# Decay gates of a gated linear attention: exponentials one step ahead, logarithms apart from them

**Trace summary.** The page is one execution under the profiler, slowest core; times in us unless marked ns, Lnnn a source line. Parts: engine busy times, 40 slices in busy tenths (PEclk is TensorE's granted clock), DMA queues, the critical chain, the costliest instruction groups (busy, mean ns, idle before and its releaser), DMA issues.

```text
span 1975.0 us, 32960 instructions
## 1 busy us (share of the span) xinstructions
PE 1837.9 (93%) x13225; PEld 1649.7 (84%) x13225; DVE 1021.1 (52%) x1376; ACT 830.2 (42%) x1211; POOL 112.8 (6%) x165
## 2 busy tenths in 40 slices
PE   6999999898999999998999998958999999999993
PEld 4888999897998999997889998947878878878872
DVE  4366554735322322335665537445576576586584
ACT  3336525323221122224365353235466465475472
POOL 1000010000101010000000100010000000000002
PEclk8999999999999999998999999988999999999995
DMA  9822234225766663224222342129577587587574
GB/s 378 337 101 86 98 137 189 86 86 190 236 231 221 237 232 122 76 85 150 68 86 87 132 183 88 53 88 364 188 296 281 184 319 272 181 326 266 184 287 140
DMA packets 96887, 362.91 MB, mean 184 GB/s; under 512 B 12196, under 2 KB 12228, under 8 KB 94976
## 3 DMA queue, kind: packets, MB, share of 16 engines
q1 hardware_dynamic: 65968, 241.07, 34.1%
q0 software_dynamic: 30800, 120.14, 17.0%
HBM read 310.80 MB, written 50.36 MB: 183 GB/s over the span
## 4 chain that ended last, share of the span: by engine, by line
PE 82%; DVE 5%; DMA 5%; ACT 4%; issue 1%; SPq 1%; POOL 0%; POOLq 0%; DVEq 0%; ACTq 0%
PE ps L626 47%; PE ps L740 16%; PE ps L758 9%; PE ps L780 2%; DMA xs<-slots 2%; PE ps L662 1%; DMA slots<-Yo_large 1%; DMA first_ada<-weights 1%; DVE mf L1882 1%; SPq L446 1%; PE ps L720 1%; PE ps L893 1%; PE ps L905 1%; PE ps L1015 1%; PE ps L700 1%
## 5 line engine op out<-in xcount | busy, mean ns | idle before, releaser
L626 PE MATMUL ps<-Hh,wh 128*128 128x260 f32 x2080 | 607.3, 292 | 22.7 <-DVE Hl L1806 17.2
L626 PE MATMUL ps<-Hl,wh 128*128 128x260 f32 x2080 | 593.7, 285 | 0.0
L626 PE MATMUL ps<-Hh,wl 128*128 128x260 f32 x2080 | 592.9, 285 | 0.0
L626 PEld LDWEIGHTS ps<-Hh,wh 128*128 128x128 f32 x2080 | 398.1, 191 | 42.6 <-issue 41.4
L626 PEld LDWEIGHTS ps<-Hl,wh 128*128 128x128 f32 x2080 | 397.9, 191 | 0.6
L626 PEld LDWEIGHTS ps<-Hh,wl 128*128 128x128 f32 x2080 | 398.0, 191 | 0.0
L1566 DVE TENSOR_TENSOR wl<-raw,wh 128x1024 fp32r<-128x1024 f32 x168 | 205.5, 1223 | 335.1 <-ACT wh L1200 334.6
L1200 ACT ACTIVATE wh<-raw 128x1024 fp32r<-128x1024 f32 x168 | 177.0, 1054 | 231.4 <-PE ps L626 228.7
L740 PE MATMUL ps<-further,XE 128*128 128x512 f32 (+1 forms) x840 | 189.8, 379 | 0.0
L740 PE MATMUL ps<-wh,XE 128*128 128x512 f32 (+1 forms) x592 | 182.7, 381 | 6.2 <-DVE XE L1680 6.2
L740 PEld LDWEIGHTS ps<-further,XE 128*128 128x128 f32 x840 | 147.2, 189 | 29.3
(11 more groups left out here) (370 smaller groups left out, 2679.3 us busy)
## 6 DMA issues: line engine op xcount, KB each, us to landing
raw<-weights SPq DMA_DIRECT2D x243, 512.0 KB, 3.4
more<-weights SPq DMA_DIRECT2D x192, 512.0 KB, 5.4
ada<-weights POOLq DMA_DIRECT2D x16, 1536.0 KB, 7.6
slots<-nothing POOLq DMA_DIRECT2D x28, 704.0 KB, 11.8
first_ada<-weights POOLq DMA_DIRECT2D x8, 2048.0 KB, 12.5
gates<-stage POOLq DMA_DIRECT2D x32, 260.0 KB, 2.8
first_ada<-weights SPq DMA_DIRECT2D x16, 512.0 KB, 16.1
g<-gates POOLq DMA_DIRECT2D x2, 3120.0 KB, 11.8
```

The lines of the kernel that those rows point to most:

```text
L626: mm = pe.matmul(out, w, v[:, cols], start=first and q == 0, stop=last and q == 2)
```

**Starting point.**

- time, median of 3 (lowest to highest): 1976.36 us (1974.95 to 1978.6)
- the profiled execution: time, span: 1976.56 us, 1975.0 us
- TensorE busy: 1837.9 us, 93%
- TensorE weight load busy: 1649.7 us, 84%
- VectorE busy: 1021.1 us, 52%
- ScalarE busy: 830.2 us, 42%
- GpSimd busy: 112.8 us, 6%
- chain that ended last, by engine: PE 82%, DVE 5%, DMA 5%, ACT 4%

**Computes.**

```python
def _mixer(h, w_in, ..., wa2, ba, ...):
    z = h @ w_in
    qa, ka, va, qb_, kb_, vb_, ga, rb, gate_a, gate_b = jnp.split(z, _split_points(), axis=-1)
    ...
    log_a = (jax.nn.log_sigmoid((ga @ wa2 + ba).astype(jnp.float32)) / GATE_TAU).reshape(b, s, GLA_HEADS, GLA_DK)
    ...
        a_out = _swa_prompt(q, k, v, sinks)
        g_out, S = _gla_chunked(gq, gk, gv, log_a, S0)
```

**Modification.** The absolute values and exponentials of the gates move from the end of step 12 into step 11, behind that step's weight split and in front of the eviction of its product. The two logarithms stay in step 12, but now stand behind the copy of the attention weights and in front of the softmax exponentials of that step. The other engines' programs keep their order.

```diff
                 s0, j0 = base["w1", l], jobs["w1", l]
 
+                def decay_exps():
+                    act.wait_ge(sem("dlg_made"), upto("dlg_made", l, 1))
+                    link(act.activation(lab[:], las[:], ACT.Abs))
+                    link(act.activation(lab[:], lab[:], ACT.Exp, scale=-1.0))
+                    act.wait_ge(sem("plg_made"), upto("plg_made", l, 1))
+                    link(act.activation(lt[:], la[:], ACT.Abs))
+                    link(act.activation(lt[:], lt[:], ACT.Exp, scale=-1.0))
+
                 def w1_tile(k):
                     if l == 0 and 0 < k <= 8 and k % 2 == 0:
                         first_row(1 + k // 2)
                     split_high(base["w1", l], k)
+                    if k == 11:
+                        decay_exps()
                     if 13 <= k:
                         weights_copied(k - 11, 1)
                     p = take(jobs["w1", l], k)
@@
                         attended_high(k - 12)
                     if 11 <= k < 19:
                         weights_copied(k - 11, 0)
+                    if k == 12:
+                        act.activation(lab[:], lab[:], ACT.Ln, bias=1.0).then_inc(sem("lab_made"), 1)
+                        act.activation(lt[:], lt[:], ACT.Ln, bias=1.0).then_inc(sem("lt_made"), 1)
                     if 9 <= k < 17:
                         exps(k - 9)
-                    if k == 12:
-                        act.wait_ge(sem("dlg_made"), upto("dlg_made", l, 1))
-                        link(act.activation(lab[:], las[:], ACT.Abs))
-                        link(act.activation(lab[:], lab[:], ACT.Exp, scale=-1.0))
-                        act.wait_ge(sem("plg_made"), upto("plg_made", l, 1))
-                        link(act.activation(lt[:], la[:], ACT.Abs))
-                        link(act.activation(lt[:], lt[:], ACT.Exp, scale=-1.0))
-                        act.activation(lab[:], lab[:], ACT.Ln, bias=1.0).then_inc(sem("lab_made"), 1)
-                        act.activation(lt[:], lt[:], ACT.Ln, bias=1.0).then_inc(sem("lt_made"), 1)
```

**Outcome.** Run time stayed within half a per cent, down by 0.43%.

| | before | after |
|---|---|---|
| time, median (lowest to highest) of 6 | 1975.36 us (1973.79 to 1978.6) | 1967.8 us (1963.98 to 1969.62) |
| ratio, 95% interval | | 0.9957 [0.9944, 0.997] |
| profiled execution: time, span | 1976.56 us, 1975.0 us | 1967.66 us, 1966.1 us |

The kernel became faster by 0.43%. On the profile's page of the kernel after, busy times (first line) and the chain by engine (second line) hardly differ from before: the work is the same, only its place in time is another.

What follows compares the result with a forecast made beforehand. TensorE was taken to bound most of the stage, ScalarE step 12. 8.3 us from earlier weight splits plus 0.4 us per layer of faster matmuls, less perhaps 1 us, gave about -8 us: 1968 us, range 1964.5 to 1974.5 us.

Steps and rivals of the forecast that it cites:

- The exponentials vanish in the idle time of step 11: ScalarE, step 11, before the eviction at 138.63 us: 3.04 us of absolute values and exponentials fit into 3.06 us idle.
- The feared wait for VectorE's copy of the gates: Step 11: gates not yet copied, ScalarE waits some 3 us, nothing hidden; +1.9 us per layer, 1980 us; chance of slower 0.05.
- Load, logarithms and reload in front of the softmax exponentials: 1.46 us later, 4.14 us won at the weight split: ScalarE, step 12: 3 x 1.28 us from 148.88 us; exponentials 1.46 us later, weight split at 154.80 instead of 158.94 us.
- 4.14 us won in each layer, 8.3 us in both: ScalarE's weight split behind the softmax exponentials starts 4.14 us earlier per layer, counted as 8.3 us for both layers.
- TensorE bounds most of the stage, and only in step 12 ScalarE does: In step 12 waits run through ScalarE's exponentials, decay block, weight split and copy; TensorE goes on at 160.60 us.
- Slow matmuls behind the stall, about 0.4 us in each layer: TensorE behind step 12's stall: 24 matmuls lose 0.87 us; about half, 0.4 us per layer, counted as gain.
- Perhaps 1 us lost to later waits: Behind the decay steps, unplaced: later waits take back perhaps 1 us of the gain.

**Why the forecast time was met, though some of its terms were not.**

The main cause: ScalarE's absolute values and exponentials of the decay gates stood, 3.04 us long, between the softmax exponentials of step 12 and the weight split and copy that TensorE waited for. In step 11 ScalarE was idle for 3.06 us in front of an eviction, and there they cost nothing. TensorE's wait for the copied attention weights fell from 4.53 to 0.54 us in each of two layers. With the exponentials moved alone the kernel took 1968.04 us, against 1976.14 us for the kernel before, run beside it: about as much as the whole change (1967.8 us). With the block only moved within step 12, behind the copy and ahead of the softmax exponentials, it took 1975.6 us, which is no gain. A second part of the gain is TensorE's clock, which no longer falls behind the wait: with the wait left as it was, but filled with needless matmuls, the kernel took 1972.39 us.

- **The exponentials vanish in the idle time of step 11.** Right. The eviction behind them starts when TensorE's product is ready, with 0.18 us of idle time left. The feared wait for VectorE's copy of the gates did not come: it ended 2.4 us ahead of the use (copy at 132.05 us for 1.22 us, use at 135.65 us). The trace before could have ruled it out: there the copy ended at 133.97 us, and the weight split, behind which the exponentials now stand, at 135.58 us.
- **Load, logarithms and reload in front of the softmax exponentials: 1.46 us later, 4.14 us won at the weight split.** Nearly right: 3.99 us were won at the split in layer 0, once the 0.71 us by which the trace after ran ahead already are taken off.
- **4.14 us won in each layer, 8.3 us in both.** Too large, by the step from ScalarE to VectorE. Behind the delayed softmax exponentials VectorE divides the weights later, and only then does it make the low part of the weight split. The chain got 3.39 and 3.41 us, 6.80 us in all. For the same reason the half of the change that moves the logarithms, 1.10 us per layer in the forecast's sum (5.60 - 3.04 - 1.46), came to 0.46 us: with the exponentials moved alone, VectorE's low part moved up by 2.93 us in layer 0 (156.63 against 160.02 us, less 0.46 us by which that trace ran ahead), with the logarithms moved too by 3.39 us. The reload, which before ran one step later while the exponentials had to wait for VectorE anyway (162.34 us), now lies on the chain (150.87 us).
- **TensorE bounds most of the stage, and only in step 12 ScalarE does.** Not so around the stall. Before, the chain of waits ran through VectorE and ScalarE already from 140 us on, 20 us ahead of the end of the stall at 160.60 us; after the change it runs through them from 148 us on for some steps, and TensorE still waits twice for about half a microsecond in each layer.
- **Slow matmuls behind the stall, about 0.4 us in each layer.** Mis-sized. Before, the granted clock was at half (1.2 GHz) behind the idle time (0.50 from 1005 to 1010 us); after, it stays at full (2.4 GHz, 1.00). From the turning of weights that waited to the next turning, with 24 matmuls between, TensorE took 4.68 us in layer 0 and 6.08 us in layer 1 before, and 3.34 us in both after, so 1.34 and 2.74 us less, 4.08 us in all. The forecast took half of the 0.87 us that the 24 matmuls alone lost in layer 0; the turning ahead of them and layer 1 were left out. With the decay block left alone and TensorE given 32 needless matmuls to fill the wait, the same work also took 3.34 us, and the kernel 1972.39 instead of 1976.14 us. The Trainium skill, in "TensorE: Matmul & The Clock Gate", part 1, says that the slow clock is the default and that activity releases it. In this wait the run agrees: the clock from 160 to 165 us was 1.00, where it had been 0.66.
- **Perhaps 1 us lost to later waits.** Mis-sized in the profiled execution, and of another kind. 3.91 us were given back between the two layers' decay steps, 3.00 us of them at one place of layer 0, where the clock fell to 0.58 (from 250 to 255 us) behind 0.91 us of idle TensorE. That the change causes this fall is not shown: the kernel before and the one with the exponentials moved alone kept 1.00 at this place, behind the same 0.91 us, while the kernel with the block moved within step 12 and the one with TensorE's wait filled, which both lack the first half of the change, fell to 0.69 and 0.73.

In the profiled executions, then, that the total was met is in part luck, as the terms that were off had opposite signs: 1.5 us too much for the block, 3.3 us too little for the clock behind it, and about 3 us too little for what was given back. Of the rest of the 8.9 us between the two spans, 0.7 us lie ahead of the change and 1.2 us behind layer 1's decay steps, with no cause shown.

**What to carry to other kernels.**

Where one engine's block sits on the chain of waits, look one step ahead on the same engine for an idle gap that ends with another engine, and measure whether the block and its inputs fit; what fitted there cost nothing here. Filling a gap that lies ahead of work on the chain is worth only what the chain does not lose again to the later start. A wait of TensorE costs more than its length when the clock falls behind it: compare the same instructions' distance at full clock, here 3.34 us against 4.68 and 6.08 us.

**What the runs showed of the hardware.**

- The clock's fall behind the same 4.53 us wait cost 1.34 us in one layer and 2.74 us in the other, behind a wait of 3.46 us (the block moved within step 12) it cost 1.53 and 1.56 us, and behind a wait of 1.59 us (the exponentials moved alone) it did not fall. At about 250 us of the span, where TensorE is idle for 0.9 us at most, it fell in three of the five profiled kernels and stayed at full in two; no relation to the change is shown. In one of the three, the one with TensorE's wait filled, TensorE was busy for all of the time from 245 to 255 us, while the granted clock was 0.93 and then 0.73.
- A table load took 1.28 us on ScalarE wherever it stood, and where the next activation had nothing else to wait for, it began 1.29 us behind the load's start (150.87 and 152.16 us in the trace after). The Trainium skill, in "ScalarE: Activation LUTs", section "What ACT_TABLE_LOAD costs", gives 1283 ns for the load, which agrees, and 1380 ns more for a drain. The measurement decides here: in the decay block 0.02 us lie ahead of the load and 0.01 us behind it, and nothing of such a drain.
